# Attention stage: keys first, queries between heads, two heads' values in alternate halves, query norm inside the exponential

**Trace summary.** How to read it: one execution, slowest core, us unless ns; L and a number is a source line. 1 busy time by engine, 2 the same in 40 slices (tenths; PEclk the granted TensorE clock), 3 DMA queues, 4 the chain that set the end, 5 groups by cost and what they waited for, 6 DMA issues and landing times. The chain is left out here.

```text
span 5352.7 us, 65523 instructions
## 1 busy us (share of the span) xinstructions
PE 4420.0 (83%) x26868; PEld 3548.2 (66%) x26868; DVE 1865.3 (35%) x3688; ACT 1138.4 (21%) x2417; POOL 686.6 (13%) x812
## 2 busy tenths in 40 slices
PE   7799647569999679999997799626579986599998
PEld 1468536546774239999997468525457752599998
DVE  0001667865551421111111001667665522411111
ACT  1100132244550201111111100142355521011111
POOL 1000325540000010010010000314430000000000
PEclk9899556779999889999998899556789998799999
DMA  6110000000002567767774110000000014388886
GB/s 227 47 37 21 2 1 1 12 1 1 1 9 102 179 232 240 240 226 240 252 230 139 41 36 21 2 1 1 11 1 1 1 74 186 139 300 298 299 302 207
DMA packets 310117, 583.40 MB, mean 109 GB/s; under 512 B 28968, under 2 KB 63784, under 8 KB 309800
## 3 DMA queue, kind: packets, MB, share of 16 engines
q1 hardware_dynamic: 299184, 543.15, 28.7%
q0 software_dynamic: 10752, 37.75, 3.2%
HBM read 543.03 MB, written 37.85 MB: 109 GB/s over the span
## 5 line engine op out<-in xcount | busy, mean ns | idle before, releaser
L1658 PE MATMUL ps<-arena 128*128 128x160 f32 (+1 forms) x8192 | 1023.4, 288 | 6.5 <-DVE arena L1709 6.5
L1658 PEld LDWEIGHTS ps<-arena 128*128 128x128 f32 x8192 | 1019.7, 192 | 7.2 <-issue 7.0
L1673 PE MATMUL ps<-arena 128*128 128x160 f32 (+1 forms) x4096 | 516.9, 288 | 1.5 <-issue 1.5
L1673 PEld LDWEIGHTS ps<-arena 128*128 128x128 f32 x4096 | 510.2, 191 | 4.5 <-issue 1.9
L406 PE MATMUL ps<-arena 128*128 128x256 f32 (+2 forms) x1920 | 393.4, 368 | 0.0
L1717 DVE TENSOR_TENSOR arena<-arena,ps 128x160 f32<-128x160 f32 (+1 forms) x256 | 78.0, 305 | 900.2 <-ACT arena L1695 900.2
L406 PEld LDWEIGHTS ps<-arena 128*128 128x128 f32 x1920 | 347.7, 190 | 45.7
L396 PE MATMUL ps<-arena 128*128 128x512 f32 (+1 forms) x960 | 349.0, 527 | 27.1 <-DMA arena<-in_w_in 27.1
L1309 PE MATMUL ps<-arena 96*128 96x512 f32 (+1 forms) x800 | 327.4, 544 | 12.9 <-ACT arena L1144 10.7
L1144 ACT ACTIVATE arena<-ps,small 128x512 f32<-128x512 f32 (+1 forms) x400 | 239.8, 608 | 372.1 <-DVE small L1254 372.1
L1323 PE MATMUL ps<-arena 128*64 128x128 f32 x2624 | 318.2, 276 | 0.3
(11 more groups left out here) (282 smaller groups left out, 5001.2 us busy)
## 6 DMA issues: line engine op xcount, KB each, us to landing
arena<-in_ex_w_gate SPq DMA_DIRECT2D x64, 2048.0 KB, 8.0
arena<-in_ex_w_up SPq DMA_DIRECT2D x64, 2048.0 KB, 12.9
arena<-in_ex_w_down SPq DMA_DIRECT2D x64, 2048.0 KB, 8.8
arena<-in_ada_w SPq DMA_DIRECT2D x24, 2048.0 KB, 8.1
arena<-in_w_in SPq DMA_DIRECT2D x20, 512.0 KB, 4.9
arena<-in_w_out SPq DMA_DIRECT2D x2, 4096.0 KB, 12.9
arena<-xres SPq DMA_DIRECT2D x4, 2048.0 KB, 8.5
xnd<-arena SPq DMA_DIRECT2D x4, 2048.0 KB, 6.6
```

The lines of the kernel that those rows point to most:

```text
L1658: mm = e.matmul(ps[:, 3 + f % 3, 256 * n:256 * n + tw], w[:, k, f * P:(f + 1) * P], XT[:, k, 0:tw], start=k == 0, stop=k == KD - 1)
L1673: mm = e.matmul(ps[:, 6 + d % 2, 0:tw], wd[:, k, d * P:(d + 1) * P], HD[:, k, 0:tw], start=k == 0, stop=k == KD - 1)
```

**Timings so far.**

| what | us |
|---|---|
| median of three executions | 5358.99 |
| span of the profiled execution | 5352.7 |
| layer 0, first part: first square to first scores | 1059.6 to 1191.6 |
| in it, TensorE's wait for the first normed latent | 37.1 |
| layer 1, first part: last latent square to first scores | 3847.2 to 3959.9 |
| in it and just ahead of it, TensorE's waits for normed latents | 33.1 |
| layer 0, 1213 to 1640: TensorE busy of 427 | 406.25 |
| layer 0, start of the last values (two heads drain from here) | 1595.9 |
| layer 1, last values matmul starts | 4337.2 |

**Task.**

```python
def _rms(x, g):
    y = x * lax.rsqrt(jnp.mean(x * x, axis=-1, keepdims=True) + EPS)
    return y * g

def _mla_q(cq, p, rope):                       # cq: (n, 256)
    q = (_rms(cq, p['mla_q_norm_g']) @ p['mla_w_uq']).reshape(b, n, 8, 96)
    q = _rms(q, p['mla_q_qk_g']).transpose(0, 2, 1, 3)
    return q if rope is None else _axial_rope(q, rope)

def _mla_kv(ckv, kr, p, rope):                 # ckv: (n, 128), kr: (n, 32)
    kv = (_rms(ckv, p['mla_kv_norm_g']) @ p['mla_w_ukv']).reshape(b, n, 8, 64 + 64)
    k_nope, v = jnp.split(kv, [64], axis=-1)
    k = _rms(jnp.concatenate([k_nope, broadcast(kr)], axis=-1), p['mla_k_qk_g'])
    k = k if rope is None else _axial_rope(k, rope)
    return k, v

def _attend(q, k, v):
    s = jnp.einsum('bhqd,bhkd->bhqk', q, k) * 96 ** -0.5
    return jnp.einsum('bhqk,bhkd->bhqd', jax.nn.softmax(s, axis=-1), v)
# latent queries see all 1280 keys; context queries (layer 0 alone) see the 256 context keys
```

**Change tried.**

- The squares of the two latents move to the end of the projection stage's ScalarE work, and their reciprocal roots to the end of the GpSimd work of the mLSTM stage. (In the mLSTM stage several semaphores are also merged into two, with the same waits; not shown.)
- The attention stage's first part makes all keys and values, and the queries of the first query tile alone. The queries of tile j+1 are made between the heads of tile j, one step after each head.
- Gains no longer take a pass over the 768 columns: they are applied as ScalarE's per-partition scale in the copy out of the turned tile, and folded into the rotation tables for the rotated tiles.
- The queries are not multiplied by their reciprocal norm. It goes, times the square root of 96, into the scale of the exponential and into its bias.
- The values of two heads are multiplied together, five key tiles at a time, and successive products write partitions 0 to 63 and 64 to 127 in turn. Four buffers hold turned probabilities in place of two, and a tile's outputs are copied out in one piece of 512 columns in place of four of 128.

```diff
         TM = V(10240, (NJ, TMW))
+        LATENTS = ((TM_CQ, 256), (TM_CKV, 128))
+        cs, cr = (latent[:, 2 * NJ * n:2 * NJ * (n + 1)].rearrange("p (c j) -> p c j", c=2) for n in range(2))
...
+                for c_, (o, w) in enumerate(LATENTS):
+                    for j in range(0 if c_ or l == 0 else JC, NJ):
+                        e.wait_ge(S("tm_out"), NJ * nt * l + NJ * (4 + c_) + j + 1)
+                        act.step(e, e.activation(V(45328, (256,))[:, 0:w], TM[:, j, o:o + w], ACT.Square, accum_out=cs[:, c_, j:j + 1]))
...
+                if l == 0:
+                    pool.step(e, rsqrt(e, cr[:, 0, :], cs[:, 0, :], EPS * LATENTS[0][1]))
+                else:
+                    pool.step(e, rsqrt(e, cr[:, 0, JC:], cs[:, 0, JC:], EPS * LATENTS[0][1]))
+                pool.step(e, rsqrt(e, cr[:, 1, :], cs[:, 1, :], EPS * LATENTS[1][1]))
                 hn[3](e, 2 * l + 1)
...
-            QT = V(0, (MH, T))
+            QT = [V(1024 * n, (MH, P)) for n in range(2)]
+            wq = V(2048, (2, MH * DQK))
+            wkv = V(3584, (MH * (DN + DV),))
+            XQ = [V(4608 + 768 * n, (MH, DQK)) for n in range(2)]
+            PT = [V(n, (NJ, P)) for n in (6144, 7424, 8704, 35040)]
...
+            full, bare = ({w: small[0:DQK, c + n:c + n + 1] for n, w in enumerate("qk")} for c in (48, 50))
+            gains = {"q": gainr[:, DN:DQK], "k": gainr[:, DQK + DN:2 * DQK]}
             sx, rx = small[:, 8:16], small[:, 16:24]
+            sq, rq = small[:, 64:72], small[:, 80:96].rearrange("p (b h) -> p b h", b=2)
             mx, sm = (small[:, 32 + 8 * n:40 + 8 * n].rearrange("p (b k) -> p b k", k=4) for n in range(2))
...
-                    n = NJ * l + j
...
                     if j >= 2:
-                        e.wait_ge(S("la_xt"), ib + items.index((j - 2, "k")) + 1)
+                        e.wait_ge(S("la_xt"), n - 1)
                     for b in range(2):
-                        kv = ps[:, 3 + b, :].rearrange("p (h q) -> p h q", h=4)
-                        if j >= jo:
-                            act.did(e.activation(XQ[j][:, 4 * b:4 * b + 4, :], ps[:, 1 + b, 0:384].rearrange("p (h q) -> p h q", h=4), ACT.Copy))
+                        kv = ps[:, 2 + 2 * (j % 2) + b, :].rearrange("p (h q) -> p h q", h=4)
+                        e.activation(XK[j % 2][:, 4 * b:4 * b + 4, 0:DN], kv[:, :, 0:DN], ACT.Copy).then_inc(S("la_cp"), 1)
                         e.activation(VV[:, j, 4 * b:4 * b + 4, :], kv[:, :, DN:DN + DV], ACT.Copy).then_inc(S("la_cp"), 1)
...
-                            e.wait_ge(S("la_cp"), 4 * (n + 1))
-                        act.settle(e)
-                        if m > ib:
-                            e.wait_ge(S("la_s"), m)
-                        e.activation(SQ, buf(it), ACT.Square).then_inc(S("la_sq"), 1)
-                        if j and (j - 1, it[1]) in items:
...
+                    if j:
+                        keys_out(e, j - 1)
+                    if j >= 2:
+                        q_copies(e, jo, j - 2)
+                keys_out(e, NJ - 1)
...
                         e.activation(PB[n % 2][:, 512 * k:512 * k + w], ps[:, k, 0:w], ACT.Exp, bias=nm[:, n % 2:n % 2 + 1],
-                                     scale=DQK ** 0.5, accum_out=sm[:, n % 2, k:k + 1]).then_inc(S("at_e"), 1)
+                                     scale=rq[:, q_no(j) % 2, h:h + 1], accum_out=sm[:, n % 2, k:k + 1]).then_inc(S("at_e"), 1)
                     if n:
                         turn(e, n - 1)
+                    if j + 1 < NJ:
+                        q_copies(e, j + 1, h)
                 turn(e, len(at) - 1)
...
+            def keys_out(e, j):
+                e.wait_ge(S("la_xt"), kb + j + 1)
+                e.activation(KT[0:DQK, :, j * P:(j + 1) * P], ps[0:DQK, 6:8, :].rearrange("p b (h t) -> p (b h) t", h=4), ACT.Copy,
+                             scale=gain_col("k", j)).then_inc(S("la_xo"), 1)
+
+            def q_copies(e, j, step):
+
+                i = q_no(j)
+                if step in (1, 2):
+                    b = step - 1
+                    e.wait_ge(S("lq_mm"), 2 * i + b + 1)
+                    if b == 0 and i >= 2:
+                        e.wait_ge(S("lq_t"), 2 * (i - 1))
+                    e.activation(XQ[i % 2][:, 4 * b:4 * b + 4, :], ps[:, (7, 1)[j == jo], 0:384].rearrange("p (h q) -> p h q", h=4), ACT.Copy).then_inc(S("lq_cp"), 1)
+                    if b:
+                        e.wait_ge(S("lq_cp"), 2 * (i + 1))
+                        if i:
+                            e.wait_ge(S("lq_s"), i)
+                        e.activation(SQQ, XQ[i % 2], ACT.Square).then_inc(S("lq_sq"), 1)
+                if step in (5, 6):
+                    b = step - 5
+                    e.wait_ge(S("lq_t"), 2 * i + b + 1)
+                    if b == 0 and i - qb >= 2:
+                        e.wait_ge(S("at_s"), bb + cum[MH * (i - qb - 1)])
+                    e.activation(QT[i % 2][0:DQK, 4 * b:4 * b + 4, :], ps[0:DQK, (7, 1)[j == jo], :].rearrange("p (h t) -> p h t", h=4), ACT.Copy,
+                                 scale=gain_col("q", j)).then_inc(S("lq_o"), 1)
...
+                def q_norm(j, step):
+                    if step == 3:
+                        i = q_no(j)
+                        e.wait_ge(S("lq_s"), i + 1)
+                        if i - qb >= 2:
+                            e.wait_ge(S("at_e"), bb + cum[MH * (i - qb - 1)])
+                            e.wait_ge(S("at_m"), ab + MH * (i - qb - 1))
+                        r = rq[:, i % 2]
+                        ins = rsqrt(e, r, sq, EPS * DQK)
+                        pool.step(e, ins)
+                        e.tensor_scalar(r, r, DQK ** 0.5, None, ALU.mult).then_inc(S("lq_r"), 1)
...
+                        q_norm(jo, j - 2)
+                for j in range(jo + 1, NJ):
+                    q_norm(j, 3)
...
-                e.wait_ge(S("la_in"), 96 * (l + 1))
+                def q_turn(j, step):
+                    i = q_no(j)
+                    if step == 3:
+                        e.wait_ge(S("lq_sq"), i + 1)
+                        if i:
+                            e.wait_ge(S("lq_r"), i)
+                        e.tensor_reduce(sq, SQQ, AX.X, ALU.add).then_inc(S("lq_s"), 1)
+                        if j >= JC:
+                            rope(e, XQ[i % 2], RTQ, "q", j).then_inc(S("lq_x"), 1)
+                        else:
+                            e.engine_nop().then_inc(S("lq_x"), 1)
+
+                for j in range(NJ):
+                    for c_, (o, w) in enumerate(LATENTS):
+                        if c_ or j >= jo:
...
-                        s4 = sin.rearrange("p (g s q) -> p g s q", g=2, s=2)
-                        for s in range(2):
-                            dve.did(e.tensor_tensor(t4[:, :, :, s, :], x4[:, :, :, 1 - s, :],
...
+                        dve.step(e, rope(e, X, RTK, "k", j))
+                    e.wait_ge(S("la_r"), n + 1)
                     e.tensor_tensor(X, X, rx.unsqueeze(2).broadcast_to([P, MH, DQK]), ALU.mult).then_inc(S("la_x"), 1)
+                    if j >= 2:
+                        q_turn(jo, j - 2)
...
                     e.tensor_scalar(PB[b][:, 0:nk], PB[b][:, 0:nk], rc[:, b:b + 1], None, ALU.mult).then_inc(S("at_p"), 1)
 
-                def head_out(n):
-                    j, h = at[n]
-                    if h % 2:
-                        e.wait_ge(S("at_o"), ab + n + 1)
-                        y = TM[:, j, 256 + P * (h // 2):256 + P * (h // 2) + P]
-                        e.tensor_copy(y, ps[:, 6 + (n // 2) % 2, 0:P]).then_inc(S("at_y"), 1)
+                def heads_out(q):
+                    e.wait_ge(S("at_o"), ab // 2 + 4 * (q + 1))
+                    e.tensor_copy(TM[:, at[MH * q][0], 256:768], ps[:, 6, :]).then_inc(S("at_y"), 1)
...
+                    if h == 0:
+                        e.wait_ge(S("lq_r"), q_no(j) + 1)
+                    e.tensor_scalar(nm[:, b:b + 1], top, rq[:, q_no(j) % 2, h:h + 1], -1.0, ALU.mult, ALU.mult).then_inc(S("at_m"), 1)
                     scale(n)
-                    if n >= 2:
-                        head_out(n - 2)
-                head_out(len(at) - 1)
+                    if j + 1 < NJ:
+                        q_turn(j + 1, h)
+                    if n >= MH and h == 3:
...
+                def back(j):
+                    n = kb + j
+                    e.wait_ge(S("la_x"), n + 1)
+                    if j:
+                        e.wait_ge(S("la_xo"), n)
+                    for h in range(MH):
+                        mm = e.transpose(ps[0:DQK, 6 + h // 4, P * (h % 4):P * (h % 4) + P], XK[j % 2][:, h, :], ident)
...
+                def q_mm(j, step):
+
+                    i = q_no(j)
+                    bank = (7, 1)[j == jo]
+                    if step in (0, 1):
+                        if step == 0:
+                            if j == jo + 1:
+                                e.wait_ge(S("la_xo"), kb + NJ)
```

(120 more changed lines are left out.)

187 lines of the change are left out of this document (69 added, 118 removed).

**Effect.** Run time went down by 1.1%.

The kernel after took 5,297.39 us (median of 4, 5,296.76 to 5,297.78), the kernel before 5,355.55 us beside it; the ratio is 0.989 (95% interval 0.9876 to 0.9905). The span of the profiled execution is 5,295.9 us in place of 5,352.7.

What follows compares the result with a forecast made beforehand. It took a serial chain per item to bound attention's first part and TensorE (busy 406 of 427 us) its second. Savings of 118 us less 18 gave about 100: 5,260 us, between 5,220 and 5,305 in 8 cases of 10.

Steps and rivals of the forecast that it cites:

- Fewer items, 41 us a layer: Attention's first part: eight and a half fewer serial items on the average, at 4.8 us each, save about 41 us a layer.
- Latents off the path, 20 us a layer: Attention's first part: latents' squares and roots leave the path, ending part of TensorE's 37.1 and 33.1 us waits; 20 us a layer.
- The 2 us a layer: Stages before attention: the squares and roots moved there cost perhaps 2 us a layer, as ScalarE and GpSimd have room.
- Two heads' values overlap: Attention's second part: values alternating column halves overlap as row halves do, saving about 0.9 us of 2.40 a head.
- Then VectorE limits a head, and nothing is gained: Second part: VectorE's limit, 5.4 us plus next queries' 2.5 us in eight heads, makes 5.7 us a head: no gain.
- Waits at tile changes and short heads, 18 us: Attention's second part: waits at tile changes and in layer 0's short heads cost some 18 us in all.
- The slower side: Second part: halves do not overlap (58 us more), query steps wait 0.6 us a head (77 us); about 5,376 us; chance 0.02.

**Why the prediction was right in direction and off in size.**

**Main cause of the outcome.** The change is 58 us faster because the part that prepares queries and keys ahead of all attention shrank by 91.3 us (132.0 to 81.6 us in layer 0, 122.0 to 81.1 in layer 1): it now makes keys and one tile's queries, 10 serial items (one tile's keys or queries) and a little more in place of 20 and 18. With the latents' squares and roots put back at the head of the stage it grew by 12.4 us again; the other 79 us are laid to the fewer items by the traces, as no run puts the queries back. The change is not faster by more because the heads' part grew by 37.2 us, and that growth is the query norm in the exponential: with constant scale and bias factor there, which leaves the norm out, the kernel took 5,257.5 us, 40 us less, and the heads' part was 5.6 us shorter than before the change.

The forecast had 122 us saved in the first parts, 4 lost in the stages ahead and 18 lost in the heads' part, 100 in all. Two things failed in it: the moved squares and roots were counted at 20 us a layer and gave about 6, and the norm in the exponential was counted at nothing.

**Fewer items, 41 us a layer: right, a little too large.** The items fall from 20 and 18 to 11, which is eight fewer on the average and not eight and a half, so the forecast's own price gives 38 us. From the first sum of squares to the first scores it took 105.3 and 98.7 us before and 65.9 and 66.3 after: 39.4 and 32.4 us, 36 on the average. The forecast priced each item at 4.8 us. In layer 0 the sums of the 20 items before start 4.6 to 6.5 us apart, 5.1 on the average, those of the ten key items after 4.3 to 10.6 apart, 6.5 on the average. (Taking the gains' pass out of the chain gave little: the shortest distance fell from 4.6 to 4.3 us, as VectorE had made that pass while GpSimd worked out the root.) Before, the round of turning the keys, storing them, the next tile's product, copies and square was partly hidden behind the tile's second item; with one item a tile it lies open. With the key pipeline one tile deeper, and nothing else changed, the part shrank by 5.3 and 8.0 us, so this is part of the reason; the kernel took 5,284.0 us.

**Latents off the path, 20 us a layer: the term mis-sized in the first part, worth about 6.** With squares and roots of the latents put back to the head of the stage, the kernel took 5,308.1 us, only 11 us more, and the stage's first part grew by 6.9 and 5.5 us. (From the stage's start to the first sum the two traces differ by more, 11.0 and 8.5 us, as the new kernel also needs less ahead of its first keys.) The forecast read TensorE's wait of 37.1 us as the price of the roots, less something for the weights. But 21.4 of the 37.1 us lie ahead of the stage's start, where TensorE had nothing to do yet, so no more than 15.7 us could be had. And behind this wait stood the loads and scaling of the weights, which the new order exposes as a wait of 7.7 us. The 2 us a layer that the forecast took off for the stages ahead don't show: these took 2.4 and 1.3 us less, within what the same code varies by from run to run.

**Two heads' values overlap: right.** Twenty value instructions take 1.31 us in place of 2.40, and all of them hold TensorE 178.2 us in place of 318.2. The forecast had taken it over from a line that alternates row halves, and counted 0.9 us a head; it was 1.1. The Trainium skill, TensorEngine Tiling (Array Packing), Key Properties, says that tiles operate independently and can load and multiply in parallel; the trace agrees, with a factor of 1.8.

**Then VectorE limits a head, and nothing is gained: right as a mechanism, with a price left out that is the second of the steps that failed.** The forecast gave the ring of maxima, bias, exponentials, sums and division, in which each step waits for the one before, 5.4 us, with the exponentials at 1.90 us as in the trace before, and a plain head (one with no work for the next queries on VectorE beside it) took 5.49. That it came so near is luck, for two errors cancel: its terms (1.72, 0.35, 1.90, 1.30) add up to 5.27 and not 5.4, and with constants in the exponential the ring measured 5.15; the rest is a price that the forecast put at nothing. It overlooked that the diff turns their scale from a constant into a column read per partition. Each exponential of 512 columns rose from 683 to 772 ns, each of 256 from 473 to 560, and the bias operation, which now reads such a column too and multiplies twice, from 0.15 to 0.21 us. That is 0.33 us in the ring of each of the 128 long heads (over 1280 keys), or 42 us. Constants gave back 40 us by the medians and 42.8 by the attention stages, and a head went from 5.49 to 5.15 us. The Trainium skill, ScalarE: Activation LUTs, section What ACT_TABLE_LOAD costs, states about 93 ns for each per-partition pointer operand of an activation; this trace shows 87 to 89. With the norm multiplied over the queries instead, one pass of about 1 us a tile, the kernel took 5,271.5 us. So the part of the change that looks like saved work, one pass per query tile less, cost 26 us net by the medians and 21 by the attention stages.

**Waits at tile changes and short heads, 18 us: too small, with long heads counted at no change.** The heads' part lost 37.2 us. The 16 short heads of layer 0 took about 10 us more than before, and the 128 long heads 5.91 us on the average in place of 5.75, about 21 us more; the rest lies at the ends. Long heads win 0.27 us each when plain. Once a tile one takes 2.8 us more than a plain one, for the next queries' sum and rotation (forecast 2.5), and those around it up to 2 us more. With the norm's price taken out, the heads' part was 5.6 us shorter than before, so the other terms of the forecast were too careful by some 24 us, and hid that price in part.

**What the overlap of the halves is worth.** With five products into one half and then five into the other, in place of in turn, the kernel took 5,309.3 us, 12 more. Plain heads stayed at 5.49 us, and those sharing TensorE with a query product became longer (6.42 and 6.68 us). This is not the whole worth, for half after half the products still overlap in part (2.02 us for 20 instructions against 1.31 in turn and 2.40 before). TensorE then needs 5.39 us for a plain head, just under the ring of 5.49. Without any overlap it would need about 5.77, an estimate from these times, and would set the pace again. No run measures that.

**The slower side** of the forecast needed halves that do not overlap and further waits between heads; the halves did overlap. 5,297 us lies inside the forecast range of 5,220 to 5,305, near its upper end.

**What to carry to other kernels.**

- Before folding a factor into a scale or bias of an operation that is in a serial ring, count how often the operation runs. Here three exponentials and one bias operation a head paid 0.33 us, 128 times, to save a pass of about 1 us 18 times.
- A wait is an upper bound for what moving its releaser, the work that ended it, gives. Take off what lies ahead of the stage (here 21.4 of 37.1 us), and look for what would have ended the wait next (here the weights).
- A sum that comes out right may hold two errors. Compare its terms with the new trace one by one: here a ring forecast at 5.4 us measured 5.49, with 0.33 us in it that the forecast had not counted.
- Work removed from a pipeline that alternates two kinds of items takes their cover away as well. Give the remaining one another buffer, or count its round trip and not its own chain.

**What was not expected of the hardware.**

- Products into the two column halves overlap in part even when their order changes the half only once. With five products to a half and then five to the other, 20 instructions took 2.02 us, against 1.31 in turn and 2.40 for one half alone; all values of the kernel held TensorE for 263.6, 178.2 and 318.2 us. In the middle of the 20, instructions start 0.05 to 0.06 us apart, elsewhere 0.11, so the second half begins before the first is done.
- TensorE's clock fell to half in the midst of a busy stage, behind a stretch with less work, but not behind every such stretch. Granted clock of the kernel after around a head with the rotation (columns: window, its length, busy us of each engine, then PEclk, DMA share, GB/s):

```profile
1296.00:1301.00 5.00, 5.00 (x38) 3.36 (x38) 2.45 (x8) 3.72 (x8) 0.00 (x0) 1.00 0.01 3
1301.00:1307.00 6.00, 3.13 (x33) 2.31 (x31) 5.06 (x12) 1.03 (x4) 2.47 (x3) 0.98 0.00 0
1307.00:1310.00 3.00, 2.85 (x4) 1.30 (x5) 1.49 (x4) 2.53 (x7) 0.00 (x0) 0.50 0.00 0
1310.00:1313.70 3.70, 3.70 (x14) 2.71 (x12) 1.79 (x5) 0.98 (x3) 0.00 (x0) 0.52 0.01 2
1313.70:1320.00 6.30, 6.30 (x61) 4.73 (x60) 3.29 (x8) 4.14 (x9) 0.00 (x0) 1.00 0.01 4
```

TensorE had been busy 3.13 of the 6 us before the fall, with idle stretches of 1.56 and 1.47 us. Then it ran at 1.2 GHz for nearly 7 us. One tile earlier the same work stood in the same stretch, and the clock stayed:

```profile
1254.00:1260.00 6.00, 3.11 (x33) 2.29 (x31) 5.04 (x12) 1.03 (x4) 2.47 (x3) 1.00 0.00 0
```

The kernel has thirteen such heads of 8.27 us; behind five the clock fell, behind eight it did not, and what decides it isn't shown. The scores show the lower clock:

```profile
1307.15 4.63 PE L1405 MATMUL ps<-arena 96*128 96x512 f32 x6 [1.47 <-ACT arena L1155]
```

against 2.31 to 2.42 us elsewhere. This is a head of 6.49 us behind one of 8.27, with one of 6.1 behind it: 1.6 us each time, on top of the forecast's count for rotation and sum.
